# One step of a hybrid diffusion backbone with expert retrieval: the wider spacing of trunk steps begins with a pass's third tile instead of its second

## The edit

The costs of trunk steps of a tile are multiplied by `PACE` (1.6) in the merging clock for the tiles t = 1, 2, 3 of a pass; after the change only for t = 2 and 3. Only passes 1 and 3 have a second tile. The order of steps inside each list stays as it is; what changes is how the two lists are merged.

```diff
         for t in range(nt):
             u = u0 + t
-            pace = PACE if t else 1.0
+            pace = PACE if t > 1 else 1.0
             add("q", 10, p, t, pace=pace)
```

## The program it belongs to

```python
def trunk_layer(x, cond, l, P, lb, ctx):
    ...
    h = rmsnorm(x, P['norm_mix'][l]) * (1 + scale1) + shift1
    proj = h @ P['w_in'][l]
    ...
    o_f, S_f = chunk_gla(q, logf_f, v_in, S0_f)
    o_b, S_b = chunk_gla(q[:, ::-1], logf_b[:, ::-1], v_in[:, ::-1], S0_b)
    ...
        attn = attend(q_nope, q_pe, k_nope, kpe, v_att)
    ...
    mix = jnp.concatenate([hg_out, attn.astype(x.dtype)], axis=-1) @ P['w_out'][l]
    x = x + gate1 * mix

    h2 = rmsnorm(x, P['norm_ffn'][l]) * (1 + scale2) + shift2
    x = x + gate2 * peer(h2, P['peer_wq'][l], P['peer_keys'][l], P['peer_u'][l], P['peer_v'][l])

def peer(h, w_q, sub_keys, u, v):
    ...
        best_s, best_pos = lax.top_k(cand_s, PEER_TOPK)
        idx = jnp.take_along_axis(cand_i, best_pos, axis=-1)
        gate = jax.nn.softmax(best_s, axis=-1)
        ue = u[idx]
        act = jax.nn.gelu(jnp.einsum('td,thkd->thk', xb, ue).astype(jnp.float32), approximate=False)
        ve = v[idx]
        return jnp.einsum('thk,thkd->td', (gate * act).astype(xb.dtype), ve)
```

## Baseline

| what | value |
| --- | --- |
| median of 3 runs | 5847.08 us (5843.45 to 5878.72) |
| the profiled execution | 5858.54 us, its span 5856.4 us |
| PE / DVE / POOL busy | 62% / 54% / 48% of the span |
| HBM read | 1603.98 MB, 274 GB/s over the span |
| gathers of u and v rows | 1342.34 MB, 59.5% of the time of the 16 DMA engines |

### Profiler output for the unedited kernel

One profiled execution on the slowest core, in us unless ns is written; L12 is line 12 of the kernel. 1 busy time (PEld: TensorE's weight loads), 2 busy tenths in 40 slices (PEclk: granted clock), 3 DMA queues, 4 the chain that ended last, 5 costly groups with the idle time before them and its releaser, 6 DMA issues. The chain is left out here.

```text
span 5856.4 us, 52419 instructions
## 1 busy us (share of the span) xinstructions
PE 3624.1 (62%) x19438; PEld 2338.4 (40%) x19438; DVE 3184.9 (54%) x7441; ACT 487.3 (8%) x1049; POOL 2800.5 (48%) x2565
## 2 busy tenths in 40 slices
PE   8762989655735754753666886855724755753527
PEld 8751676443524142240434363543624243240101
DVE  0237520674287568467474775275187577467460
ACT  0111000001101010110101100101100010110000
POOL 0002554000046776766566776300047776766776
PEclk9865778556757978987867987955757977987769
DMA  4324998100359999998889998700349999998999
GB/s 169 122 92 145 347 332 330 53 1 34 98 182 390 401 339 391 373 374 312 350 322 389 401 412 302 281 0 16 104 170 387 410 336 385 388 377 315 418 379 376
DMA packets 447244, 1610.96 MB, mean 275 GB/s; under 512 B 55312, under 2 KB 57232, under 8 KB 445328
## 3 DMA queue, kind: packets, MB, share of 16 engines
q0 software_dynamic: 368640, 1342.34, 59.5%
q1 hardware_dynamic: 78352, 265.27, 12.4%
HBM read 1603.98 MB, written 3.44 MB: 274 GB/s over the span
## 5 line engine op out<-in xcount | busy, mean ns | idle before, releaser
L555 POOL DMA_INDIRECT ring<-in_peer_u,eidx x1280 | 1530.8, 1196 | 2396.2 <-DVE eidx L1292 1542.5
L1316 DVE CUSTOM_DVE_ANT_0 ring<-ring,h 128x1024 f32<-128x1024 f32 x1280 | 1528.7, 1225 | 536.5 <-DMA ring<-in_peer_u,eidx 517.1
L555 POOL DMA_INDIRECT ring<-in_peer_v,eidxT x1280 | 1269.4, 992 | 637.0 <-issue 324.7
L810 PE MATMUL acc<-ring,wz 128*32 128x512 f32 x5120 | 1226.5, 661 | 437.0 <-DMA ring<-in_peer_v,eidxT 428.9
L810 PEld LDWEIGHTS acc<-ring,wz 128*32 128x32 f32 x5120 | 285.8, 116 | 1256.5 <-issue 1186.8
L651 PE MATMUL pp<-wqb 64*128 64x128 f32 x1920 | 219.1, 399 | 343.1 <-DVE wqb L1106 343.1
L776 PE MATMUL pp<-hT,wring 128*128 128x128 f32 x2560 | 354.1, 302 | 102.2 <-DMA wring<-in_w_q 95.3
L776 PEld LDWEIGHTS pp<-hT,wring 128*128 128x128 f32 x2560 | 334.3, 213 | 129.5 <-DMA wring<-in_w_q 109.2
L651 PEld LDWEIGHTS pp<-wqb 64*128 64x128 f32 x1920 | 193.7, 295 | 390.7 <-issue 388.1
L794 PE MATMUL pp<-cond,wring 128*128 128x2 f32 x1536 | 306.9, 337 | 36.2 <-DMA wring<-in_w_ada 36.2
L794 PEld LDWEIGHTS pp<-cond,wring 128*128 128x128 f32 x1536 | 306.1, 311 | 41.5 <-DMA wring<-in_w_ada 21.2
(11 more groups left out here) (184 smaller groups left out, 3666.9 us busy)
## 6 DMA issues: line engine op xcount, KB each, us to landing
wring<-in_w_q SPq DMA_DIRECT2D x160, 512.0 KB, 6.9
wring<-in_w_in SPq DMA_DIRECT2D x125, 512.0 KB, 5.6
wring<-in_w_ada SPq DMA_DIRECT2D x96, 512.0 KB, 4.7
wring<-in_w_out SPq DMA_DIRECT2D x80, 512.0 KB, 6.7
ring<-in_peer_u,eidx POOLq DMA_INDIRECT x1280, 6.8
ring<-in_peer_v,eidxT POOLq DMA_INDIRECT x1280, 6.8
wqb<-in_wqb SPq DMA_DIRECT2D x4, 1152.0 KB, 7.4
wkvb<-in_wkvb SPq DMA_DIRECT2D x4, 1024.0 KB, 4.9
```

What stands on the lines that cost most here:

```text
L555: pool.indirect_dma_start(ring[:, n % GR, :], None, A[table], bass.IndirectOffsetOnAxis(ap=rows, axis=0),).then_inc(s_g[n % GR], 16)
L810: ins = nc.tensor.matmul(acc[32 * q:32 * q + 32, half * 512:(half + 1) * 512], wz[:, at:at + 32], row[:, half * 512:(half + 1) * 512], sta ...
L1316: v.tensor_tensor_reduce(rows, rows, h2[:, u % 2, :], 1.0, 0.0, ALU.mult, ALU.add, dot[:, n:n + 1])\
```

## Forecast, written ahead of the run

From about 1,700 us on, gathers of expert rows were taken to bound the kernel, except in one hole. Hole -90, collisions +110, longer mixing -65 sum to -45 us: 5800 us, between 5725 and 5890.

## On the chip

Change in run time: +3.1%.

The kernel after takes 6043.49 us (median; 6028.38 to 6057.47) against 5864.12 us for the kernel before in the same comparison: a ratio of 1.0309, 95% interval 1.029 to 1.0329. The change costs 179 us, where 5800 us had been forecast. The profiled execution has a span of 6040.9 us.

A forecast was written before the change was run, and what follows sets the result against it.

The forecast's parts named there:

- the hole: Stretch before the last pass's gathers, 3740 to 4300 us, transfers busy 0.20, trunk nearly alone: to shrink by about 90 us.
- the first tile's u rows: Stretch in passes 1 and 3 gathering only these rows, now holding the second tile's steps: 110 us lost in all.
- where u and v rows mix: Later stretches of passes 1 and 3: v rows mix longer with the next tile's u rows, giving 65 us back.
- the trunk that left the hole: About 95 more of pass 3's trunk was to lie under gathers; the sum has no cost for it.
- the collision of the second tile's selection with the first tile's u rows: Passes 1 and 3: 265 us of VectorE against some 205 us of transfers, 55 us lost in each.
- counter-case: Mixed stretches stall on long VectorE steps like u stretches: nothing comes back, each collision costs 75 us, giving 5907 us.

## Review

### Why the prediction was wrong

The measured time is 6043.49 us, 179 us slower than before; forecast were 5800 us, at most 5890.

**The main cause.** The new order puts the expert selection of several tiles beside u gathers, whose rows VectorE itself must consume, instead of beside v gathers, which TensorE consumes. With the selection cut from eight heads to one in all tiles that select beside gathers, and the order of each kernel kept, the kernel before took 5815.3 us and the kernel after 5823.3 us: 8 us apart, no more than their runs spread, instead of 179. So 171 of the 179 us come from the selection as the new order places it. The selection work left out is the same in both, some 460 us of VectorE's time; it had cost 48 us in the old order and 220 us in the new one.

The forecast's sum can be held against the traces term by term (in us; the traces differ by 180 in these parts):

| part of the run | forecast | measured | measured with the selection cut to one head in both kernels |
| --- | --- | --- | --- |
| the hole | -90 | -102 | -102 |
| the first tile's u rows, to the gelu behind them, passes 1 and 3 | +110 | 88 + 94 = +182 | 32 + 34 = +66 |
| then to pass 1's last gelu, and to the end of pass 3, where u and v rows mix | -65 | 62 - 12 = +50 | 16 - 43 = -27 |
| between pass 1's last gelu and the hole, where the trunk that left the hole now runs | nothing | +50 | +56 |
| sum | -45 | +180 | -7 |

Only the hole came out as forecast. The mixed rows are 115 us off, the first tile's rows 72, and the trunk that moved, put at nothing, 50.

**The step that failed first: the collision of the second tile's selection with the first tile's u rows, put at 55 us a pass.** It came from totals of one stretch, 265 us of VectorE against 205 us of transfers (60 us, taken as 55), as if each could fill the other's gaps. They can't. In pass 3 the other trunk steps and dots come first, 177 us in which VectorE is busy for 123 and the transfers run at a share of 0.86; the eight selections come last, in a block of 117 us in which VectorE is busy for 111 us and the transfers run at 0.54. Ten buffers don't bridge it: in that block POOL waited 59.1 us for dots to free a buffer, about 8 us for each selection of 9.7 us. VectorE's slack lay in the first part, where selection couldn't use it. Measured in place of 55 us: from the first tile's lists to the gelu behind its dots the time went from 220 to 308 us in pass 1 and from 220 to 314 us in pass 3, so 88 and 94 us. The larger collision of the forecast's own counter-case, 75 us each, was still too small (and that case, 5907 us, lay outside the stated range). Selection makes up 56 and 60 of these us; 32 and 34 stay with it cut to one head. Of those, 13 to 15 us pass between the last dot and its gelu, which now stands behind steps of the next tile; before, it followed within 1 us. With the second tile's selection alone cut to one head, the kernel took 5930.6 us: 113 us came back. With selection held until the dots of the tile before were done, in all tiles, the kernel took 5902.3 us and the last pass 1524 us, against 1622 us after the change and 1540 us before it.

**The 65 us that longer mixing of v and u rows was to give back.** They turned into a loss of 50, the largest miss of the sum, since the mixed stretches took selections too: the third tile's and the fourth's now meet 20 and 19 u steps (2 and 12 before), and pass 2's selection meets 9 where it had met only v rows; its window of 103 us has a share of 0.66. From the first tile's gelu to the end, the last pass gained 12 us (1320 to 1308). With the selections cut the same part went from 1303 to 1260 us: 43 us in one pass, so the benefit exists, but selection eats it.

**The hole, expected 90 us shorter.** This was right as far as it went: it shrank by 102 us, from 564 to 462. What failed was to count that as gained. The trunk steps that left the hole now run under the gathers, and with the selections cut the gather stream before the hole grew by 104 us while the hole shrank by 102. The transfers' busy time in the hole fell from 0.19 x 564 = 107 us to 0.15 x 462 = 69 us, so about 38 us of transfers moved into a stream whose transfers were already at 0.93. The Trainium skill, in "Trainium Kernel Development and Optimization", section "Key Constraints", says that transfers issued from different engines' queues run on the same 16 DMA engines and interleave; the trace agrees, in that the profile books both on the 16 engines in the same stretch: 79.0% of their time for the gathers and 9.7% for the weights in the 672 us before the hole (kernel after, selections cut). The transfers alone are not the whole of it: these 672 us were 616 in the kernel before with the same cut, with about the same bytes of weights (25.6 and 25.0 MB), and POOL's waits for the sums in `acc` to free a buffer grew from 77 to 138 us. That TensorE reaches these sums later because more of the trunk's matmuls stand in between fits this, but no run isolated it.

**The forecast of the last pass** had to be a loss by the same sum, since nothing follows that pass and no hole can shrink: -65 / 2 + 55, about 22 us. With the change made in the last pass alone the kernel took 5933.3 us, 69 us slower.

### What to carry to other kernels

An engine's slack in a stretch is of use only to work that stands where the slack is: a block of work on the engine that frees a ring's buffers stops the transfers once the ring is full, so look at the windows of the block itself and not at the totals of the stretch. Put such work beside transfers that another engine consumes; here a tile's selection left the transfers full beside v rows (share 1.00 to 1.02) and idle for 54 us beside u rows alone. And a hole that closes because its work moves under a stream that is nearly full is a gain only by what that stream doesn't grow: time both stages.

### What the hardware showed that was not expected

The issue of a gather on POOL takes 0.93 or 0.94 us beside most of the selection's instructions and up to 1.99 us beside VectorE's dots (kernel after, timeline from 4535 us on, rows of POOL and VectorE):

```profile
4537.52 1.97 POOL L555 DMA_INDIRECT ring<-in_peer_u,eidx  x1 [0.30 <-issue]
4538.61 1.22 DVE L1316 CUSTOM_DVE_ANT_0 ring<-ring,h 128x1024 f32<-128x1024 f32 x1
4539.75 1.22 DVE L1316 CUSTOM_DVE_ANT_0 ring<-ring,h 128x1024 f32<-128x1024 f32 x1
4539.80 1.98 POOL L555 DMA_INDIRECT ring<-in_peer_u,eidx  x1 [0.31 <-issue]
...
4549.58 0.94 POOL L555 DMA_INDIRECT ring<-in_peer_u,eidx  x1 [0.31 <-issue]
```

What counts is when in a dot the issue begins. Over the whole kernel after, the 237 issues of u or v rows that began within 0.2 us of a dot's start took 1.98 us in the median, the 69 that began 0.8 to 1.0 us after it 1.15 us, and those that began later 0.94 us: the issue is longer by about what is left of the dot. With 0.30 us between two, issues that begin with a dot come every 2.28 us, one for each two dots, and so the ring can refill slowly just after a selection, when the dots come in a burst.

The Trainium skill, in "SBUF — State Buffer", section "Who interferes with whom", states that a VectorE instruction with two SBUF inputs contends with a GpSimd instruction that reads SBUF. The dot reads two SBUF tensors and the gather its list of rows, and the longer issue agrees with it. So do two other rows of the kernel after: beside a reciprocal of 3.35 us, which has one input (line 1102), 13 issues took at most 0.94 us, and beside a product of two tensors of 128x512 (line 1105) 23 issues took 1.45 us in the median. Not every row fits: beside the two-input comparison of the selection (line 1283) the issues stayed at 0.94 us. So the cause was not shown, nor how much of the loss it carries.
